# Hybrid decoder layer on eight cores: trimmed products on TensorE, zero products and a new load order at the start

### What is the reference?

```python
D_MODEL, SEQ, DEPTH = 1024, 1024, 1
u = rmsnorm(h, norm_g[l])
z = jnp.einsum('bsd,de->bse', u, w_in[l])
(rg_x, rg_gate, fq, fk, fv, ff, f_gate,
 mq, mk, mv, mi, mf, mo, m_gate) = jnp.split(z, splits, axis=-1)
y_rg = rglru(rg_x, ...) * jax.nn.silu(rg_gate)          # conv of 4, then a linear recurrence over the tokens
y_fox = forgetting_attention(fq, fk, fv, ff, ...) * jax.nn.silu(f_gate)
y_ml = mlstm(mq, mk, mv, mi, mf, mo, ...) * jax.nn.silu(m_gate)
y = jnp.concatenate([y_rg, y_fox, y_ml], axis=-1)
h = h + jnp.einsum('bse,ed->bsd', y, w_out[l])
gate = jax.nn.sigmoid(jnp.einsum('bsd,de->bse', rmsnorm(h, ple_norm_g[l]), w_ple_gate[l]))
h = h + gate * jnp.einsum('bsp,pd->bsd', p[l], w_ple[l])

# in forgetting_attention, per head; c is the running sum of log_f
s = jnp.einsum('bhqd,bhkd->bhqk', qb, kh) * scale + cq[..., :, None] - c[..., None, :]
s = jnp.where(mask, s, -jnp.inf)
w = jax.nn.softmax(s, axis=-1)

# in mlstm, per chunk of 128 tokens
C_new = decay[..., None, None] * C + jnp.einsum('bhs,bhsd,bhse->bhde', wk, kt, vt)
```

### Which lines change?

Products: the one-row product of zeros ahead of the mLSTM state is gone, and the first state product opens the bank itself. The mask's product takes rounded copies of identity and mask (fp32r in place of f32). The product of the keys' sums spans 64 rows in place of 2; GpSimd clears those rows ahead of its own weight chunk 16, once the RG work is through.

Start: weight chunk 0 is loaded, rounded and split ahead of the activations and of the parameters. VectorE clears a tile of zeros, and TensorE does four f32 products of 512 columns on it before its first real one, in a bank that the real one then opens anew.

Order: chunks 8 and 9 are rounded and split before the values' copies, 10 to 12 after them (all five were split ahead of them). The SyncE queue no longer waits for the last split activations; the RG weights are loaded six weight loads later.

```diff
@@ -66,6 +66,7 @@
 QUARTER = HALF // 2
+WARM = 4
 END = ((slice(0, HALF), slice(0, HALF)), (slice(HALF, HALF + QUARTER), slice(0, QUARTER)),
@@ -248,7 +249,6 @@
         ident, mask, tri, ones = [cst[:, i, :] for i in range(4)]
-        zeros = cst[0:1, :, :].rearrange("p i c -> p (i c)")[:, 1:P + 1]
         prm = at("prm", [P, N_PRM], F32, o + 2 * KB)
@@ -312,9 +312,10 @@
         row_l = at("row_l", [P, P], FR, o + 4 * KB + 512)
-        ones_r = at("ones_r", [P, P], FR, o)
+        ones_r, ident_r, mask_r = [at(n, [P, P], FR, o + 512 * i) for i, n in enumerate(("ones_r", "ident_r", "mask_r"))]
         o += 6 * KB
         rstd_row = at("rstd_row", [P, S], F32, o)
+        filler = at("filler", [P, HALF], F32, o)
         qT = at("qT", [P, FOX_H // 2, P], F32, o)
@@ -379,6 +380,8 @@
         s_yr, s_qn, s_or = sem("y_rg_ready"), sem("q_normalised"), sem("ones_rounded")
+        s_fill = sem("filler_set")
+        s_sz = sem("last_rows_cleared")
@@ -422,7 +425,7 @@
                     sp.wait_ge(s_gd, GD_ROWS)
-                    sp.wait_ge(s_rd, RD * RG_T)
+                    sp.wait_ge(s_sz, 1)
                     for e in range(2):
@@ -434,11 +437,12 @@
+            load("main", 0)
             for k in range(KD):
...
                     sp.dma_start(xraw[n][:, :], io["xT"][k * P:(k + 1) * P, h * HALF:(h + 1) * HALF]).then_inc(l_x[n], 16)
-                    if h == 0:
+                    if h == 0 and k:
                         load("main", k)
@@ -452,9 +456,9 @@
-            sp.wait_ge(s_xl, 2 * KD)
-            sp.dma_start(wad[:, :, :, :], io["wad"]).then_inc(l_wad, 16)
-            for kind, n in order[RING - KD + OWN_RING:]:
+            for i, (kind, n) in enumerate(order[RING - KD + OWN_RING:]):
+                if i == 6:
+                    sp.dma_start(wad[:, :, :, :], io["wad"]).then_inc(l_wad, 16)
                 load(kind, n)
@@ -471,6 +475,10 @@
                 i = j % OWN_RING
+                if j == 16:
+                    g.wait_ge(s_rd, RD * RG_T)
+                    g.memset(sums_r[:, :, :].bitcast(F32), 0.0).then_inc(s_sz, 1)
                 g.wait_ge(l_own[i], 16 * (j // OWN_RING + 1))
@@ -499,6 +507,10 @@
+            pe.wait_ge(s_fill, 1)
+            for i in range(WARM):
+                mm(V_BANK[7], filler[:, 0:P], filler[:, :], start=True, stop=True)
@@ -705,7 +717,7 @@
                     pe.wait_ge(l_row, 64)
-                    pe.wait_ge(s_or, 1)
+                    pe.wait_ge(s_or, 3)
                 else:
@@ -714,10 +726,10 @@
                     for e in range(2):
-                        two = slice(FOX_D * e, FOX_D * e + 2)
-                        mm(S_BANKS[e][:, half(c)], ones_r[two, :], sums_r[two, p, half(c)], start=False, stop=(c == 0))
+                        d = slice(FOX_D * e, FOX_D * (e + 1))
+                        mm(S_BANKS[e][:, half(c)], ones_r[d, :], sums_r[d, p, half(c)], start=False, stop=(c == 0))
                 for e in range(2):
-                    mm(S_BANKS[e][:, OWN0:], ident, mask, start=False, stop=True).then_inc(s_sc, 1)
+                    mm(S_BANKS[e][:, OWN0:], ident_r[:, :], mask_r[:, :], start=False, stop=True).then_inc(s_sc, 1)
@@ -783,12 +795,9 @@
                     pe.wait_ge(s_mc, 1)
-                if b == 0:
-                    mm(pC[:, 0:2 * CV], zeros, vt[unit % 2][0:1, :, :].rearrange("p h e -> p (h e)"), start=True,
-                       stop=False)
                 for i in range(2):
-                    last = mm(pC[:, i * CV:(i + 1) * CV], kw[unit % 2][:, i, :], vt[unit % 2][:, i, :], start=False,
-                              stop=(b == OWN - 1 and i == 1))
+                    last = mm(pC[:, i * CV:(i + 1) * CV], kw[unit % 2][:, i, :], vt[unit % 2][:, i, :],
+                              start=(b == 0 and i == 0), stop=(b == OWN - 1 and i == 1))
                 last.then_inc(s_st, 1)
@@ -955,6 +964,7 @@
+            main_hi(0)
             act.wait_ge(l_prm, 16)
@@ -972,6 +982,8 @@
+                if k == KD - 1:
+                    main_hi(KD, KD + 1)
                 for b in {4: (0, 1), 5: (2, 3), 6: (4, 5), 7: (6, 7)}.get(k, ()):
@@ -981,7 +993,6 @@
             act.wait_ge(s_row, 2)
-            main_hi(*range(KD, KD + 5))
@@ -992,6 +1003,7 @@
                 af(rstd_row[:, half(h)], bank[:, :], ACT.Copy).then_inc(s_rr, 1)
+            main_hi(*range(KD + 2, KD + 5))
@@ -1301,6 +1313,7 @@
+            v.memset(filler[:, :], 0.0).then_inc(s_fill, 1)
             v.memset(mxw[:, :], 0.0).then_inc(s_mi, 1)
@@ -1325,6 +1338,7 @@
+            main_lo(0)
             dve.wait_ge(l_prm, 16)
@@ -1353,6 +1367,7 @@
+            main_lo(KD, KD + 1)
             dve.wait_ge(s_row, 2)
@@ -1365,7 +1380,7 @@
             dve.wait_ge(s_cl, 6)
-            main_lo(*range(KD, KD + 5))
+            main_lo(*range(KD + 2, KD + 5))
@@ -1664,6 +1679,8 @@
                     v.tensor_copy(ones_r[:, :], ones).then_inc(s_or, 1)
+                    v.tensor_copy(ident_r[:, :], ident).then_inc(s_or, 1)
+                    v.tensor_copy(mask_r[:, :], mask).then_inc(s_or, 1)
                 if b == 2:
...
                 if b == 6:
```

### What did one profiled run look like?

How to read it: one execution, slowest core, us unless ns; L and a number is a source line. 1 busy time by engine, 2 the same in 40 slices (tenths; PEclk the granted TensorE clock), 3 DMA queues, 4 the chain that set the end, 5 groups by cost and what they waited for, 6 DMA issues and landing times. The chain is left out here.

```text
span 374.9 us, 4830 instructions; the slowest of 8 cores (370.8 to 374.9 us)
## 1 busy us (share of the span) xinstructions
PE 358.9 (96%) x1765; PEld 280.2 (75%) x1765; DVE 207.7 (55%) x380; ACT 193.5 (52%) x344; POOL 90.8 (24%) x90
## 2 busy tenths in 40 slices
PE   0999999999999999999999999999999999999995
PEld 0788887668866777777787888888888766667884
DVE  1743470555798954982543112432115779777876
ACT  3655852264837835745911012413417578666675
POOL 0000193832000074610000000267384000222520
PEclk9999999999999999999999999999999999999999
DMA  6989964401110122200510002633240995255941
GB/s 178 319 287 310 283 216 113 140 30 56 28 58 26 36 79 74 68 1 2 184 42 0 0 2 81 206 86 84 72 139 29 271 307 163 74 198 143 270 151 56
DMA packets 24390, 45.55 MB, mean 121 GB/s; under 512 B 2864, under 2 KB 3760, under 8 KB 24368
## 3 DMA queue, kind: packets, MB, share of 16 engines
q1 hardware_dynamic: 23664, 44.57, 39.3%
q10 hardware_dynamic: 704, 0.69, 0.6%
HBM read 44.65 MB, written 0.52 MB: 121 GB/s over the span
## 5 line engine op out<-in xcount | busy, mean ns | idle before, releaser
L480 POOL CAST own_h<-own_raw 128x512 fp32r<-128x512 f32 x40 | 29.2, 731 | 243.7 <-DMA own_raw<-in_w_own 188.8
L494 PE MATMUL pA<-main_h,xh 128*128 128x512 f32 x188 | 78.1, 416 | 1.0 <-DVE main_l L1316 0.8
L496 PE MATMUL pA<-main_h,xl 128*128 128x512 f32 x188 | 73.6, 392 | 0.0
L495 PE MATMUL pA<-main_l,xh 128*128 128x512 f32 x188 | 73.3, 390 | 0.0
L1316 DVE TENSOR_TENSOR main_l<-main_raw,main_h 128x512 fp32r<-128x512 f32 x82 | 57.2, 737 | 8.9 <-ACT main_h L955 8.5
L482 POOL TENSOR_TENSOR own_l<-own_raw,own_h 128x512 fp32r<-128x512 f32 x40 | 55.3, 1382 | 3.2
L955 ACT ACTIVATE main_h<-main_raw 128x512 fp32r<-128x512 f32 x82 | 47.3, 624 | 10.1 <-DMA main_raw<-in_w_all 9.9
L494 PEld LDWEIGHTS pA<-main_h,xh 128*128 128x128 f32 x188 | 35.3, 188 | 9.1 <-DVE main_l L1316 2.4
L496 PEld LDWEIGHTS pA<-main_h,xl 128*128 128x128 f32 x188 | 35.3, 188 | 7.8
L495 PEld LDWEIGHTS pA<-main_l,xh 128*128 128x128 f32 x188 | 35.4, 188 | 6.7 <-issue 0.7
L494 PE MATMUL pA<-xh,main_h 128*128 128x512 f32 x64 | 27.5, 430 | 0.0
(11 more groups left out here) (353 smaller groups left out, 692.9 us busy)
## 6 DMA issues: line engine op xcount, KB each, us to landing
main_raw<-in_w_all SPq DMA_DIRECT2D x40, 256.0 KB, 4.1
own_raw<-in_w_own SPq DMA_DIRECT2D x36, 256.0 KB, 2.7
main_raw<-in_w_out SPq DMA_DIRECT2D x24, 256.0 KB, 4.1
xraw<-in_xT SPq DMA_DIRECT2D x16, 256.0 KB, 8.3
xn<-in_x SPq DMA_DIRECT2D x8, 512.0 KB, 8.6
main_raw<-in_w_own SPq DMA_DIRECT2D x12, 256.0 KB, 5.1
late_raw<-in_w_gate SPq DMA_DIRECT2D x10, 256.0 KB, 6.3
main_raw<-in_w_gate SPq DMA_DIRECT2D x6, 256.0 KB, 7.9
```

What stands on the lines that cost most here:

```text
L480: g.tensor_copy(own_h[i][:, :], own_raw[i][:, :]).then_inc(s_oh, 1)
L494: mm(bank, st_h, mv_h, start=first, stop=False)
L495: mm(bank, st_h, mv_l, start=False, stop=False)
L496: return mm(bank, st_l, mv_h, start=False, stop=last)
```

### How fast was the old version?

| what | value |
|---|---|
| time, median of 3 runs | 381.69 us (379.61 to 414.14) |
| profiled execution, its own time | 376.78 us |
| its span, slowest core | 374.9 us (cores 370.8 to 374.9) |
| TensorE busy | 358.9 us, 96% |
| VectorE, ScalarE, GpSimd busy | 207.7, 193.5, 90.8 us |
| start of ScalarE's first copy, released by the parameters' load | 7.17 us |
| TensorE waits on another engine, all named ones | 11.5 us, of which 8.6 before its first product |
| granted clock of TensorE, medians of the two dies | 0.999 and 1.000 |
| DMA share, 10 to 50 us | 0.83 to 1.04 of 16 engines |

### Did it help?

Run time went down by 1.3%.

The changed kernel took 375.39 us (median), the kernel before 380.5 us (median of six runs, three of them new). The ratio is 0.9873, with a 95% interval of 0.9841 to 0.9905: 4.8 us faster, 1.3%. The forecast was 375.5 us, within 2%.

The account below looks back on a forecast made before the run. TensorE was taken to bound the kernel, busy for 96% of the span. Savings of 3.3 + 1.2 + 1.0 + 0.4 = 5.9 us gave about 375.6 us; predicted 375.5 us, range 371.8 to 378.5.

Parts of the forecast that it names:

- the start: First products: zero products take over the slow pace (3.0 us) and an earlier chunk 0 adds 0.35 us; 3.3 us saved.
- the state's zeros: Zeros ahead of the mLSTM state: 0.70 us long, some 0.6 not overlapped, twice; removing them saves 1.2 us.
- the mask: Mask products of a score pair take 0.47 us; rounded, about half, in four pairs: 1.0 us saved.
- the sums: Keys' sums over 64 rows may avoid a change of row shape: 0.1 us a pair, 0.4 us in all.
- The way to end slower: Chunks 10 to 12 late for RG products or delaying VectorE's emptying of banks: 385 us; slower by over 2%: 0.03.
- the order of splits and loads: Removes no present TensorE wait, only lets the values' copies start earlier, which a faster start needs; counted as nothing.

Follow-up runs that it names:

- second measurement: The unaltered changed kernel timed once more, beside the kernel before on one chip of the experiments: 373.53 us, ratio 0.9875 (0.9833 to 0.9917).
- the scores undone: Changed kernel with the scores' two additions as before (sums over two rows, mask in f32), all else kept: one time, 372.94 us.

### Why was the prediction right, and where a step of it was not?

**The main cause.** The kernel is bound by TensorE's queue, and the change shortens it in two places. The values' stage, the first one, ends about 3.2 us sooner on the latest core whose clock stayed up (last product at 51.7 or 51.8 us instead of 54.9), as products of zeros take over the slow pace of the start and the copies of the values no longer stand behind late weight chunks. The part behind it is 2.5 us shorter at the median core (320.1 to 317.6 us from there to the end), as the products for the state's zeros, the mask and the keys' sums are trimmed. Each part was also put into the kernel before alone: the trimmed products gave a ratio of 0.9937, the zero products with the new order of splits 0.9938, and the product of the two, 0.9875, is what the whole change measured the second time; what the earlier loads add is too small for these ratios to show. On core 3, the slowest before, the change made 369.0 us of 374.9, 5.9 us. The time of all eight cores moved by 4.8 us (ratio 0.9873), and by 4.7 us in a second measurement (0.9875).

**The sum.** Forecast were 3.3 us at the start, 1.2 for the state's zeros, 1.0 for the mask and 0.4 for the sums: 5.9 us. That was the gain of core 3 to the tenth, but partly by terms that cancel. That the time itself, 375.39 us, came within 0.1 us of the forecast 375.5 is luck. The forecast started from 381.69 us (from which 5.9 us lead to 375.8, not 375.6), while the kernel before took 380.5 us in the measurement, and the gain was 4.8 us: two misses of about 1.1 us cancel.

- The start, forecast 3.3 us. Sixteen products at a slow pace of 0.41 us were to be taken over by products of zeros. The trace shows it: the products stand 0.23 to 0.24 us apart from 8 us on, and core 3 ends the stage 3.6 us earlier. With the zero products left out of the change, the products stand 0.43 us apart until 14 us and the latest core ends the stage 2.4 us later. In the time their own share is less sure: the change without them stands at 0.9910, with them at 0.9875, and the intervals overlap. The span of the median core, averaged over the runs, points the same way: 3.2 us below the kernel before without them, 4.5 with them. The term was sized on core 3, which had the longest slow stretch: 14 of its first sixteen products stood 0.4 us or more apart, on the seven others it was 8 to 12. At the median core the values' stage ends 1.6 us earlier (52.8 to 51.2 us), half of what was forecast. A core whose data came early gained nothing here: core 2 had its first product at 5.7 us before and at 7.0 us after, behind the zeros, and ends the stage at 50.7 us in both. That chunk 0 comes first was to bring the first product forward by 0.35 us; on the latest core it did by 0.4, from 8.6 to 8.2 us.
- The state's zeros, forecast 1.2 us: 0.82 us twice, 1.6 us. The row of the product was 0.70 us long, but the place between its neighbours shrank from 1.42 to 0.60 us.
- The mask, forecast 1.0 us: 0.20 us in four pairs, 0.8 us. The sums over 64 rows, forecast 0.4 us: also 0.20 us in four pairs, 0.8 us. Before, the products over 2 rows began 0.53 us behind the start of the last product over 64 rows, where those products follow each other in 0.43; now they begin 0.03 us behind it and overlap with it. The Trainium skill, TensorEngine Tiling (Array Packing), section Key Properties, says: "Changing tiling mode (not just tile) drains the TensorE". The 0.2 us saved fit one such change fewer, but no run separates it from another effect of the row count.
- The step that was left out: what waits behind these products. Of the score part's 1.6 us, 1.1 arrive with the trimmed products alone and 1.3 by the comparison with the scores undone. Between the first and the last pair 1.2 us were trimmed and the stretch shrank from 35.3 to 34.7 us, and back to 35.3 when this part alone was undone. TensorE's first wait for a copy of the probabilities grew from 0.8 or 0.9 to 1.2 or 1.3 us instead. The trimmed products alone were worth 2.4 us (0.9937) against a forecast of 2.6.
- The way to end slower that the prediction named, weight chunks 10 to 12 coming late behind the values' copies, did not occur: TensorE's waits for a split chunk are 0.7 or 0.8 us in all on every core, before and after.

**The step that failed: the order of splits and loads "removes no wait that TensorE has now", so "I count nothing for it".** The first half is true of the kernel before, and the prediction even said that a faster start needs the order; but it priced the order at zero as if the zero products had their 3.3 us by themselves. They don't: put into the kernel before alone, they gave 0.9993 (0.9966 to 1.0021), nothing clear of noise. The values then ended sooner, and TensorE stood 0.6 to 1.3 us on half of the cores for the values' copies, which ScalarE did behind chunks whose loads were late. With the chunk splits moved around those copies the wait was gone and the ratio 0.9938. Of that step of 2.1 us the wait explains about half; the rest is open. A late chunk 0 cost too: behind the zero products alone one core waited 1.87 us for it, fell to a granted clock of 0.50 for some 3 us and was the slowest. The start's term could come true on core 3 because the change brought both parts together. Nor is it sure that the order is worth nothing by itself: the change without the zero products stands at 0.9910, the trimmed products alone at 0.9937, so order and loads may bring 1.0 us without them, though the intervals overlap.

**What was not foreseen** is that all eight cores together gain less than the core that the sum was read from. Core 3 was the slowest before and had the longest slow stretch. Over the runs of the second measurement the slowest core gained 4.5 us (375.8 to 371.3 us on average) and so did the median core (373.8 to 369.3). In the first measurement cores 6 and 7 had a granted clock of 0.81 for parts of the time from 14 to 55 us and ended at 373.4 and 372.3 us where the others ended by 369.5. That does not explain the missing 1.1 us: the ratio is the same in the second measurement, where the lowered clock was absent. In the runs that the ratios compare, the kernel before took 379.0 to 381.7 us in the first one and 376.3 to 379.2 us on the two chips of the experiments, so that clock may have held it back as well; this is not shown, as its clocks in those runs are not on record. A late load can hold a core back too: in the second measurement a weight load that was 1.9 us late kept one core busy until 371.2 us.

### What carries over to other kernels?

Products of zeros that fill TensorE's wait for its first data buy the full pace for the real ones on the cores whose data come late. A core that waited again behind them lost the pace in one case and kept it in others. The gain reaches the end only if whoever empties the banks at the end of that stage is ahead of the new schedule: look in the trace for the copies that had slack only because the start was slow, and move them in the same change. Price a product by the distance between its neighbours, before and after, not by the length of its row. When all cores run the same program and the last one counts, read a gain from the median core and not from the slowest one, which is likely to be the one with the most to gain: here the whole got four fifths (4.8 of 5.9 us).

### What did the runs show of the hardware that was not expected?

- At the slow pace of the start the granted clock reads 1.00: core 3 before, 8 to 14 us, products 0.43 us apart. Behind the zero products, when core 5 fell back, it reads 0.50 at the same distance. The pace at the start is to be read from the products, not from the clock's column.
- With the zero products put alone into the kernel before, one core stood still for 1.87 us behind 6.7 us of zero products, and the clock read 0.50 from a microsecond after the real products began. With the order of splits added, two cores that waited 2.2 and 2.0 us for chunk 0 read 1.00 and kept the full pace.
- The slow stretch at the start differs between cores of one execution: 8 to 14 products that stood 0.4 us or more apart in the kernel before, until 9.2 to 14.7 us.
- The lowered clock came on two cores of a die, not on all four: cores 6 and 7 had a mean of 0.979 in the profiled execution (0.81 in its windows) and of 0.978 to 0.983 in three more runs, cores 4 and 5 0.990 to 1.000 in the same four. The Trainium skill, TensorE: Matmul & The Clock Gate, part 1, tells of a peak-current limiter at 13/16 that holds for a whole die. The level agrees with the 0.81 here; that the whole die has it does not. The experiments could name no part of the kernel that it belongs to: on their two chips, in the runs that the ratios compare, no core's mean was below 0.991.
- GpSimd's clearing of 128x4096 took 3.5 us and fell into a stretch in which it had been idle for 53.8 us; it cost nothing that the traces show.
